# Expert loop of a recurrent decoder trunk: tokens gathered and outputs accumulated by indirect transfers on row copies in memory

### What does this kernel compute?

```python
def moe_swiglu(x, w_router, b_router, w_gu, w_down):
    probs = jax.nn.softmax((x @ w_router + b_router).astype(F32), axis=-1)
    top_p, top_i = lax.top_k(probs, TOP_K)                      # 2 of 8 experts
    top_p = top_p / jnp.sum(top_p, axis=-1, keepdims=True)
    gates = jnp.sum(jax.nn.one_hot(top_i, N_EXPERTS, dtype=F32) * top_p[..., None], axis=-2)
    y = jnp.zeros_like(x)
    for e in range(N_EXPERTS):
        y = y + (gates[..., e:e + 1] * swiglu(x, w_gu[e], w_down[e]).astype(F32)).astype(x.dtype)
    return y
```

### What does the change do?

Two arrays in memory are new, `h_rows` and `x_rows`, with 288 rows of tokens and 96 spare rows (`ROWS`). Before the loop POOL stores the normed tokens and the residual in them. In the loop:

- the gather on TensorE is replaced by an indirect transfer of POOL from `h_rows` by an index `row_next` into `xg_tok`, and 8 transposes on TensorE (`next_tokens`), which stand behind `project("u", 6)`;
- the scatter on TensorE is replaced by an indirect transfer of POOL that adds the 96 rows of `ye` to `x_rows` by the index `row_now`; `ye` is one copy by ACT, and `output_lo`, `add_piece` and the six blocks leave the loop;
- index and gates come from three products of `sel` with `gate_token` (a column of gates and a column of token numbers), `item_rows`, at nth = 3; the three transposes for `selT` leave the loop;
- `ACT` splits the next tokens at piece 40 (`next_hi`), DVE too (`tokens_lo`), before `down(6)`;
- the last item's output is scattered on TensorE as before, onto `x_acc` read back from `x_rows`.

```diff
 GB, UB, YB, TB, MB = (0, 1), (2, 3), (4, 5), 6, 7
-LOOP_TURNS = {0: 4, 1: 4, 2: 4, 3: 4, 4: 1, 5: 1, 6: STEPS, 7: 7}
+LOOP_TURNS = {0: 4, 1: 4, 2: 4, 3: 4, 4: 1, 5: 1, 6: STEPS, 7: 1}
+ROWS = T + CAP
...
+            for kt in range(KT):
+                gp.wait_ge(*copied(f"Mh{kt}"))
+            token_rows(h_rows, h_tok, rows_stored)
+            for kt in range(KT):
+                gp.wait_ge(*copied(f"Mx{kt}"))
+            token_rows(x_rows, x_acc, rows_stored)
...
+            with gp.Fori(0, n_items) as i:
+                gp.wait_ge(*loop_before(MB, 0, i))
+                for b in YB:
+                    gp.wait_ge(bank_free[b], i + (static_turns[b] + 1))
+                gp.wait_ge(marked, i * 2 + 1)
+                gp.tensor_tensor(turn_mark[:, :], pad_row[0:1, :], pad_row[0:1, :], ALU.add).then_inc(marked, 1)
+                gp.indirect_dma_start(x_rows[:, :], bass.IndirectOffsetOnAxis(ap=row_now[:, :], axis=0), ye, None,
+                                      compute_op=ALU.add).then_inc(scattered, 16)
+                gp.wait_ge(*loop_before(MB, 1, i))
+                gp.wait_ge(marked, i * 2 + 2)
+                gp.tensor_tensor(turn_mark[:, :], pad_row[0:1, :], pad_row[0:1, :], ALU.add).then_inc(marked, 1)
+                gp.indirect_dma_start(xg_tok, None, h_rows[:, :], bass.IndirectOffsetOnAxis(ap=row_next[:, :], axis=0))\
+                    .then_inc(gathered, 16)
...
+            def item_rows(out):
+
+                for tt in range(TT):
+                    mm = pe.matmul(out[0:CAP, 0:2], sel[:, tt, :], gate_token[:, tt, :], start=(tt == 0), stop=(tt == TT - 1))
+                return mm
...
+                def next_tokens(i):
+
+                    pe.wait_ge(gathered, i * 16 + 16)
+                    for half in range(2):
+                        b = GAB[half]
+                        pe.wait_ge(*loop_before(b, 3, i))
+                        for m in range(4):
+                            kt = 4 * half + m
+                            mm = pe.transpose(psum[b][:, m * CAP:(m + 1) * CAP], xg_tok[:, kt * P:(kt + 1) * P], ident[0:CAP, 0:CAP])
+                        mm.then_inc(bank_full[b], 1)
...
                     turn_act(nth - 1)
+                    if nth == 3:
+                        pe.wait_ge(sel_ready, i + 2)
+                        pe.wait_ge(*loop_before(MB, 0, i))
+                        item_rows(psum[MB]).then_inc(bank_full[MB], 1)
                     project("u", nth)
-                    if nth == 1:
-                        output_read(i)
-                    scatter(nth - 1, i, MB, nth - 1)
+                    if nth == STEPS - 1:
+                        next_tokens(i)
                     down(nth - 1)
                 turn_act(STEPS - 1)
-
-                pe.wait_ge(now_ready, i + 1)
-                pe.wait_ge(*loop_before(MB, 6, i))
-                for tt in range(TT):
-                    pe.matmul(psum[MB][0:CAP, TT * P:TT * P + 1], sel_now[:, tt, :], gate_now[:, tt:tt + 1],
-                              start=(tt == 0), stop=(tt == TT - 1))
-                for tt in range(TT):
-                    mm = pe.transpose(psum[MB][0:CAP, tt * P:(tt + 1) * P], sel_now[:, tt, :], ident[:, :])
-                mm.then_inc(bank_full[MB], 1)
...
-                gather(next_bank)
                 down(STEPS - 1)
...
+                    if due == ("u", STEPS - 1, 1):
+                        next_hi(i)
...
+                    if due == ("g", 1, 0):
+                        ve.tensor_copy(gate_token[:, :, 0:1], tab_gate[:, bass.ds(i * TT + TT, TT)].unsqueeze(2))
                         select(lambda tt: bass.ds(i * TT + (TT + tt), 1), sel_ready)
+                    if due == ("g", 4, 0):
+                        ve.wait_ge(*loop_full(MB, 0, i))
+                        ve.wait_ge(scattered, i * 16 + 32)
+                        ve.tensor_copy(slot_gate[:, :], gate_next[:, :])
+                        ve.tensor_copy(row_now[:, :], row_next[:, :]).then_inc(row_taken, 1)
+                        ve.wait_ge(row_taken, i + 1)
+                        next_rows(psum[MB]).then_inc(bank_free[MB], 1)
+
+                    if due == ("u", STEPS - 1, 1):
+                        for half in range(2):
+                            ve.wait_ge(hi_ready, i * HI_TURNS + (2 + STEPS - 1 + half + 1))
+                            tokens_lo(half, psum[GAB[half]]).then_inc(bank_free[GAB[half]], 1)
                 turned_lo(STEPS - 1, i)
```

More of the change, by code:

```diff
@@ L169, in bank_plan @@
     use("Mga1", 3)
+    use("Mgt", 7)
     return uses, turns
@@ L443, in trunk_kernel @@
         sel_ready = sem("sel_ready")
-        now_ready = sem("now_ready")
         ye_hi_ready = sem("ye_hi_ready")
+        tok_ready = sem("tok_ready")
+        row_taken = sem("row_taken")
+        marked = sem("marked")
+        rows_zero = sem("rows_zero")
+        rows_stored = sem("rows_stored")
+        scattered = sem("scattered")
+        gathered = sem("gathered")
+        last_ready = sem("last_ready")
+        x_back = sem("x_back")
         fsq_ready = sem("fsq_ready")
@@ L731, in _ @@
             gp.memset(area(2304, MH * T), 0.0).then_inc(qz_zero, 1)
+            gp.wait_ge(qz_zero, 2)
+            for rows_out, done in ((h_rows, rows_zero), (x_rows, scattered)):
+                gp.dma_start(rows_out[T:ROWS, :], area(2304, D, rows_=CAP)).then_inc(done, 16)
             mixer_lo(2)
@@ L756, in _, with token_rows @@
             gp.wait_ge(S_stored, C_DONE)
+            gp.iota(gate_token[:, :, 1:2], [[P, TT], [0, 1]], -MANY, 1, **small).then_inc(tok_ready, 1)
+            gp.iota(pad_row[:, :], [[0, 1]], T, 1, **small).then_inc(tok_ready, 1)
+            gp.memset(turn_mark[:, :], 0.0).then_inc(marked, 1)
+            gp.iota(row_now[:, :], [[0, 1]], T, 1).then_inc(tok_ready, 1)
+            gp.wait_ge(tok_ready, 3)
+            gp.wait_ge(scattered, 16)
+            def token_rows(dram, sbuf, done, back=False):
+                for tt, (t0, n) in enumerate(TS):
+                    a, b = dram[t0:t0 + n, :], sbuf[0:n, tt, :]
+                    gp.dma_start(*((b, a) if back else (a, b))).then_inc(done, 16)
@@ L759, in _ @@
+            gp.wait_ge(scattered, n_items * 16 + 16)
+            gp.wait_ge(marked, n_items * 2 + 1)
+            gp.tensor_tensor(turn_mark[:, :], pad_row[0:1, :], pad_row[0:1, :], ALU.add).then_inc(marked, 1)
+            token_rows(x_rows, x_acc, x_back, back=True)
         @block.tensor
@@ L1601, in _, with read_output @@
             n_items = ac.value_load(tab_i[0:1, 15:16], min_val=NE, max_val=NE + MORE)
-            def read_output(i):
+            def read_output(i, out):
+                ac.wait_ge(scattered, i * 16 + 16)
                 for half in range(2):
@@ L1991, in _ @@
             free_step(ve.tensor_copy(a_tok[0:STACK, 2], bk[0:STACK, 4 * MH:6 * MH].rearrange("p (a h) -> p a h", a=2)), "L1at")
+            ve.wait_ge(qz_zero, 2)
+            ve.wait_ge(rows_zero, 16)
+            ve.wait_ge(scattered, 16)
             for j in range(4):
@@ L2204, in _, with next_rows @@
             copy_residual((2, 4, 5, 6, 7))
+            def next_rows(bk):
+                ve.tensor_copy(gate_next[:, :], bk[0:CAP, 0:1])
+                return ve.tensor_scalar(row_next[:, :], bk[0:CAP, 1:2], float(MANY), pad_row[:, 0:1], ALU.add, ALU.min)
+            free(next_rows(take("Mgt")), "Mgt")
             ve.wait_ge(table_ready, 1)
@@ L2264, in _ @@
+                turned_lo(STEPS - 1, i)
+            for tt in range(TT):
+                ins_ = ve.tensor_scalar(sel[:, tt, :], slot_no[:, :], tab_pos[:, bass.ds(n_items * TT + (tt - TT), 1)], None, ALU.is_equal)
+            ins_.then_inc(last_ready, 1)
+            output_lo()
+            ve.wait_ge(*loop_full(MB, 0, n_items))
+            ve.tensor_copy(selT[:, :], psum[MB][0:CAP, 0:TT * P]).then_inc(bank_free[MB], 1)
+            ve.wait_ge(x_back, 48)
             for n in range(6):
-                add_piece(n, n_items, (MB, TB)[n % 2], n // 2)
+                add_piece(n, n_items, (MB, TB)[n % 2], n // 2 + 1 - n % 2)
```

77 lines of the change are left out of this document (40 added, 37 removed).

### Where does the old version spend its time?

One profiled execution on the slowest core, in us unless ns is written; L12 is line 12 of the kernel. 1 busy time (PEld: TensorE's weight loads), 2 busy tenths in 40 slices (PEclk: granted clock), 3 DMA queues, 4 the chain that ended last, 5 costly groups with the idle time before them and its releaser, 6 DMA issues.

```text
span 1766.8 us, 23834 instructions
## 1 busy us (share of the span) xinstructions
PE 1695.6 (96%) x9030; PEld 1322.7 (75%) x9030; DVE 1240.7 (70%) x1254; ACT 982.4 (56%) x835; POOL 97.8 (6%) x119
## 2 busy tenths in 40 slices
PE   7899999999998998999999999999999999999996
PEld 5886799999797776677677677677677777777774
DVE  5623456644723535897897887887887887897895
ACT  4413343324422513776766776776776776776773
POOL 2312000000240300000000000000000000000000
PEclk9899999999987998999999999999999999999998
DMA  8245345445350341998998998998998998998990
GB/s 257 82 146 167 120 154 165 160 148 174 108 143 24 78 96 48 331 359 310 342 361 295 363 361 292 365 363 293 368 351 302 368 362 287 364 356 298 360 361 28
DMA packets 229414, 437.78 MB, mean 248 GB/s; under 512 B 15404, under 2 KB 82016, under 8 KB 229360
## 3 DMA queue, kind: packets, MB, share of 16 engines
q1 hardware_dynamic: 224224, 421.27, 68.0%
q0 software_dynamic: 4464, 13.39, 2.8%
q10 hardware_dynamic: 672, 2.36, 0.4%
HBM read 428.72 MB, written 8.28 MB: 247 GB/s over the span
## 4 chain that ended last, share of the span: by engine, by line
PE 91%; DVE 5%; ACT 3%; issue 1%; DMA 0%; POOL 0%; SPq 0%; DVEq 0%; ACTq 0%
PE bank L822 23%; PE bank L824 23%; PE bank L823 23%; PE bank L816 7%; PE bank L1259 3%; PE bank L1314 1%; DVE w_lo L2235 1%; PE bank L1020 1%; PE bank L897 1%; PE bank L807 1%; ACT w_hi L1618 1%; PE bank L950 1%; PE bank L1279 1%; PE bank L1280 1%; PE bank L986 1%
## 5 line engine op out<-in xcount | busy, mean ns | idle before, releaser
L2235 DVE TENSOR_TENSOR w_lo<-ring,w_hi 128x2048 fp32r<-128x2048 f32 x336 | 765.9, 2289 | 125.7 <-ACT w_hi L1618 125.2
L1618 ACT ACTIVATE w_hi<-ring 128x2048 fp32r<-128x2048 f32 x336 | 641.8, 1917 | 255.1 <-PE bank L824 255.1
L822 PE MATMUL bank<-w_hi,xg_hi 128*96 128x512 f32 x896 | 357.7, 399 | 17.9 <-DVE w_lo L2235 17.9
L824 PE MATMUL bank<-w_hi,xg_lo 128*96 128x512 f32 x896 | 354.2, 395 | 0.0
L823 PE MATMUL bank<-w_lo,xg_hi 128*96 128x512 f32 x896 | 352.4, 393 | 0.0
L822 PE MATMUL bank<-work_split 128*128 128x288 f32 (+2 forms) x848 | 253.5, 299 | 18.2 <-DVE work L1678 9.6
L822 PEld LDWEIGHTS bank<-w_hi,xg_hi 128*96 128x96 f32 x896 | 145.0, 162 | 80.8 <-DVE w_lo L2235 23.2
L823 PE MATMUL bank<-work_split 128*128 128x288 f32 x656 | 196.9, 300 | 0.0
L824 PE MATMUL bank<-work_split,ring_lo 128*128 128x288 f32 x656 | 196.5, 300 | 0.0
L824 PEld LDWEIGHTS bank<-w_hi,xg_lo 128*96 128x96 f32 x896 | 145.1, 162 | 63.4
L823 PEld LDWEIGHTS bank<-w_lo,xg_hi 128*96 128x96 f32 x896 | 145.5, 162 | 58.9
(11 more groups left out here) (376 smaller groups left out, 1781.3 us busy)
## 6 DMA issues: line engine op xcount, KB each, us to landing
ring<-in_moe_w_gu_dram SPq DMA_DIRECT2D x224, 1024.0 KB, 7.1
ring<-in_moe_w_down_dram SPq DMA_DIRECT2D x112, 1024.0 KB, 7.2
ring<-in_ffn_w_gu_dram SPq DMA_DIRECT2D x22, 1024.0 KB, 5.1
ring<-in_gla_w_in_dram SPq DMA_DIRECT2D x12, 1024.0 KB, 7.6
ring<-in_mlstm_w_in_dram SPq DMA_DIRECT2D x12, 1024.0 KB, 5.3
ring<-in_ffn_w_down_dram SPq DMA_DIRECT2D x8, 1024.0 KB, 5.1
out_dram<-work POOLq DMA_DIRECT2D x9, 512.0 KB, 3.3
ring<-in_gla_w_out_dram SPq DMA_DIRECT2D x4, 1024.0 KB, 5.2
```

The source lines that it names most:

```text
L822: pe.matmul(out, w_hi_, x_hi, start=first, stop=False, skip_group_check=True)
L824: return pe.matmul(out, w_lo_, x_hi, start=False, stop=last, skip_group_check=True)
L1618: ac.activation(w_hi[:, j % SPLIT, :], src, ACT.Copy).then_inc(whi_ready, 1)
L2235: ve.tensor_tensor(w_lo[:, j % SPLIT, :], src, w_hi[:, j % SPLIT, :].bitcast(F32), ALU.subtract)\
```

### What were the times without the change?

| | |
|---|---|
| median of 3 runs | 1769.53 us (1767.53 to 1769.68) |
| the profiled execution, its own time | 1768.61 us |
| its span in the profile | 1766.8 us |
| TensorE matmul busy | 1695.6 us (96%) |
| DVE / ACT / POOL busy | 1240.7 / 982.4 / 97.8 us |
| loop over items | from 709.2 us to about 1748 us of the span |
| matmuls of the loop with 512 columns | 8 x 504 |

### What happened to the run time?

Change in run time: -1.7%.

The changed kernel took 1739.21 us (median of 4 runs, 1738.32 to 1740.14), the kernel before 1769.28 beside it. The ratio is 0.9832, with an interval from 0.9815 to 0.9849: 30 us or 1.7% faster. The forecast was 1727, with a range of 1712 to 1750. The sign and the range held; the time is 12 us above the number. The profiled execution took 1740.0 us with a span of 1738.2, so the span is 28.6 us shorter than before.

What follows compares the result with a forecast made beforehand. TensorE was taken to bound the loop: 5.6 us less per item, 45 over eight, plus 0.7 before and behind the loop and 3 for the clock, took 1768.6 to 1727 us, range 1712 to 1750.

Steps and rivals of the forecast that it cites:

- The forecast's own, narrower range: 1720 to 1738 us, from a wait of 1.6 to 2.7 and a clock loss of 0 to 14; chance 0.72.
- The first rival: In the loop, transfers become the bound at 355 GB/s: 127.6 us per item, time 1751 us; chance 0.10.
- The bound: In the loop TensorE is late, ACT and the transfers are not; an item takes 129.9 us.
- Removed and added work: TensorE per item: 8.9 us removed (scatter blocks, gates, `selT` transposes, gather), 1.1 us added (`next_tokens`, `item_rows`).
- The wait that takes the gather's place: TensorE before `down(6)` waits 2.0 us for `aT_lo` behind `w_lo` 41, counted 2.2 with the slow first matmul; bounds 0, 2.7.
- The clock: The new wait lowers TensorE's clock in two of eight items, 1.7 us each: 3 us, bounds 0 and 14.
- Before the loop: One more DVE copy in the chain of small steps to the table, which ends with ACT's `xg_hi`: 0.2 us.
- Behind the loop: `selT` is copied between `ye_lo` and the first scatter block: 0.53 us.
- POOL holding up DVE: In the loop indirect issues hold `w_lo`; TensorE loses 3.6 us twice per item, 57 us, time 1784; chance 0.05.
- The indirect transfers' cover: Gather covered by 38 us, scatter by about 60, so costed at nothing; rival that one takes longer: chance 0.03.
- The signs it named: Period 124.2 us, eight 2.0 us waits before `down(6)`, 1.54 before g0, clock low in two items, `w_lo` 2.29.

Runs made afterwards that it cites:

- experiment 2: Changed kernel with DVE making `aT_lo` of the last step before, not after, the last `w_lo`: 1723.0 us, ratio 0.9731 to the kernel before.
- experiment 1: Changed kernel with eight constant products, result unread, on TensorE between `turn_act(6)` and `down(6)`: 1728.39 us, ratio 0.9767 to the kernel before.
- experiment 6: Changed kernel with ACT making an item's first high part once the piece three before it is used: 1719.53 us, ratio 0.9716 to the kernel before.
- experiment 12: Changed kernel with one constant product on TensorE between `turn_act(6)` and `down(6)`: 1737.85 us, ratio 0.9817 to the kernel before.
- experiment 4: Changed kernel with the first `item_rows` before the loop in PSUM bank 0 instead of 7: 1737.11 us, ratio 0.9814 to the kernel before.
- experiment 7: Changed kernel with four edits: `aT_lo` earlier, `next_tokens` after `turn_act(6)`, bank 0 for the first `item_rows`, earlier first high part: 1704.15 us.
- experiment 9: Kernel of experiment 7 with the third product of each triple in the expert loop left out, all transfers and splits kept: 1650.5 us.
- experiment 11: Kernel of experiment 7 with POOL's 1x1 instruction ahead of the gather's transfer replaced by one of 128x1024 elements: 1703.56 us.

### Why was the prediction right, and by what it was off?

- **The forecast.** Sign and range held, and a good part of that is the width of the range. The forecast's own, narrower range of 1720 to 1738 is missed by 1 us, and it did not come out of its bounds: with the clock at 14 and the wait at 2.7 they reach 1743. All terms that were off (the periods, the clock, the start, the end) made the kernel slower than forecast, so nothing cancelled. The first rival's 1751 was said to be nearly all in the range up to 1750, where its own number is not; that had no effect here.
- **The bound.** Right. TensorE set the loop's pace before and after; the edits that gave it time in the loop gained that time.
- **Removed and added work.** Right: at full clock the period is 124.49 where 124.3 was counted.
- **The wait that takes the gather's place.** Right in place, cause and size: behind `w_lo` 41 on DVE, 2.05 us against 2.0. Moving `aT_lo` ahead of it (experiment 2) took away 0.8.
- **The clock.** The mechanism was named, its size was not: 3 us were "a choice", two items of eight; measured are 7 x 1.57 = 11 us, near the upper bound of 14. This one term is 8 of the 12 us, and experiment 1 shows it alone. The choice of two items had nothing behind it; the price of one (1.7) was good. What makes a single item fall is not known (experiments 6 and 12).
- **Before the loop.** "DVE has one more copy in its chain of small steps", priced at 0.2, was wrong. This counted the added instructions and not the bank that `item_rows` waits for. The start was 1.8 us later; experiment 4 puts at least 1.55 of it on the bank, and no run shows a cost of the added copies.
- **Behind the loop.** The 0.53 for `selT` is right; the clock, which fell while the blocks ran (0.9), was not thought of. Together 1.4.
- **The rivals.** Transfers as the bound: refuted up to 389 GB/s (experiments 7 and 9). POOL holding up DVE: `w_lo` kept its 2289 ns; POOL's small additions waited for DVE instead, and even a wide instruction, which did hold up one `w_lo` by 0.7 us per item, cost no time (experiment 11). The indirect transfers' cover: 6.7 and 9.0 us against 38 and 60.
- The signs it named: `w_lo` kept its 2.29 us, TensorE had no wait on `gathered`, and the 1.54 before g0 came again. The clock was to be "below 1.0 in two items or so": it was in seven.

### What carries over to other kernels?

Work that is taken out of the bounding engine is won only up to the wait that it was covering: follow the operand of the next instruction, here `aT_lo` queued behind a 2.3 us instruction that nobody needed yet, and put small work of the same engine into the gap. A wait of near 2 us can cost more than its length, since TensorE's clock can fall behind it (here 1.6 us more each time). In three of four kernels with such waits six or seven items of eight fell and in one two, so put a price on it as on any other term. When a small product is added ahead of a loop, look at the last reader of the PSUM bank that it is given.

### What did the runs show of the hardware?

- In this loop TensorE's clock fell to 1.2 GHz in none of the items with waits of 1.11, 1.25, 1.54 and 1.56 us, in 7 of 8 with 1.8, and in 7, 6 and 2 of 8 with 2.05. Eight or two small constant products in the wait, which cut it to 0.24 and 1.56 us, kept the clock up; one, which left 1.8, didn't. Behind the loop, after a wait of 1.78, the clock fell in ten kernels and stayed up in two.
- An addition of a single number on POOL took 0.18 us with DVE idle and 1.86 to 2.22 beside DVE's `w_lo`, to 0.05 us behind its end.
- An indirect gather of 96 rows of 4 KB took 0.94 us to issue and landed in 6.8; an indirect adding scatter of the same size took 1.45 and landed in 9.1 (medians of the changed kernel). Neither disturbed the ring's loads in a way that an engine waited for.
- One core's transfers ran at 389 GB/s over 880 us, at double the landing time (14.1 us for a piece of 1 MB, in experiment 9).
